# Moving weight casts, mixing-weight loads and the memory norm to other stages of a decoder layer

### Which function is being tuned?

```python
xn = rms_norm(h, norm_mix_g)
ca, cb, q, k, v, gl = split(xn @ w_in)
y_conv = conformer_conv(ca, cb, ...)          # 31 taps, layer norm, silu, 1024 channels
y_attn = sliding_window_gqa(q, k, v, ...) @ w_attn_out
g = sigmoid(gl)
merged = g[0] * y_conv + g[1] * y_attn
h = h + merged @ w_mix_out                    # 2048 x 2048 by 2048 x 2048
h = h + memory_cross_attention(rms_norm(h, norm_x_g), rms_norm(mem, norm_mem_g), ...)   # 256 memory rows
h = h + hierarchical_moe(rms_norm(h, norm_moe_g), ..., w_gu, w_dn)                      # 32 experts, top 2
```

### Which lines change?

Casts: 6 instead of 5 for each convolution column, 3 for each of the four blocks of the convolution's norm (none before), 1 instead of 4 for each tile of the mixing stage; the other stages keep theirs. That makes 48 + 12 + 9 + 32 + 48 and leaves 11 to the mixing stage. The buffers of the mixing weights, of the first merged tiles and of the residual are allocated before the memory stage, which now issues their loads; the store of the last merged tiles is waited for there instead of at the end of the gate stage. The norm of the memory rows moves into the gate stage. SyncE's order of loads in the mixing stage changes: merged tiles four ahead, residual tiles issued after the norm's store.

```diff
 def stage_conv: pool_prog
             for c in range(8):
-                self.precast(5, taps, 4 * c)
+                self.precast(6, taps, 4 * c)
                 self.ring_to(2 * c + RING + 2)
 def stage_conv_norm:
+        def pool_prog():
+            for n in range(4):
+                self.precast(3, silu_done, 8 * n)
 def stage_c:
+        MEM_AT = (8, 24)
         def sp_prog():
-            sp.dma_start(out=self.mt[:], in_=I['mem'][0:128, :]).then_inc(self.s_mem_loaded[0], 16)
+            sp.dma_start(out=mt[:], in_=I['mem'][0:128, :]).then_inc(mem_loaded, 16)
             for jp in range(KC // 2):
+                if jp == 1:
+                    sp.wait_ge(mem_norm, 3)
+                    sp.dma_start(out=mt[:], in_=I['mem'][128:256, :]).then_inc(mem_loaded, 16)
...
-            for b in range(2):
-                sp.wait_ge(mg_stored[b], 16 * KC // 4)
+        def act_mem(m):
+            act.wait_ge(mem_loaded, 16 * (m + 1))
+            act.activation(out=ms[m][:], in_=mt[:], func=AF.Square, accum_out=ssq[:]).then_inc(mem_norm, 1)
+            act.wait_ge(mem_norm, 3 * m + 1)
+            act.activation(out=sd[:], in_=ssq[:], func=AF.Sqrt, bias=self.epsc, scale=1.0 / D).then_inc(mem_norm, 1)
+            act.wait_ge(mem_rstd, m + 1)
+            act.activation(out=ms[m][:], in_=mt[:], func=AF.Copy, scale=rstd[:]).then_inc(mem_norm, 1)
         def act_prog():
             for i in range(4 * KC):
+                if i in MEM_AT:
+                    act_mem(MEM_AT.index(i))
 def stage_m:
+        def load_wmix(cg):
+            pool.dma_start(out=self.wmix[cg][:].rearrange("p k c -> p (k c)"), in_=I['w_mix_out'][cg]).then_inc(self.wmix_loaded[cg], 16)
         def sp_prog():
-            sp.dma_start(out=mt[1][:], in_=I['mem'][128:256, :]).then_inc(self.s_mem_loaded[1], 16)
+            for b in range(2):
+                sp.wait_ge(self.s_mg_stored[b], 16 * KC // 4)
+            for t in range(3):
+                sp.dma_start(out=self.mgt[t][:].rearrange("p k t -> p (k t)"), in_=self.mergedS[t]).then_inc(self.mgt_loaded[t], 16)
+                sp.dma_start(out=self.h[t][:], in_=I['x'][t * 128:(t + 1) * 128, :]).then_inc(self.x_loaded[t], 16)
         def pool_prog():
+            load_wmix(0)
+            load_wmix(1)
             self.ring_to(N_CH)
+            load_wmix(2)
+            load_wmix(3)
         def act_prog():
-            for m in range(2):
-                act.wait_ge(self.s_mem_loaded[m], 16)
...
 def stage_d:
         def pool_prog():
-            for cg in range(4):
-                pool.dma_start(out=wmix[cg][:].rearrange("p k c -> p (k c)"), in_=I['w_mix_out'][cg]).then_inc(wmix_loaded[cg], 16)
...
             for i in range(NT):
-                self.precast(4 if i < NT - 1 else N_CASTS, m_full, done('o', i, 0))
+                self.precast(1 if i < NT - 2 else N_CASTS, m_full, done('o', i, 0))
         def sp_prog():
-            for t in range(3):
-                sp_mgt(t)
-                sp_x(t)
             sp.dma_start(out=wrt[:], in_=I['w_rt'].rearrange("p (k c) -> p k c", k=KC)).then_inc(wrt_loaded, 16)
+            sp_x(3)
+            sp_x(4)
+            sp_mgt(3)
             for i in range(NT + 1):
-                if i + 3 < NT:
-                    sp_mgt(i + 3)
-                    sp_x(i + 3)
+                if i + 4 < NT:
+                    sp_mgt(i + 4)
                 if i > 0:
                     sp_hn(i - 1)
+                if 0 < i < NT - 4:
+                    sp_x(i + 4)
```

More of the change, by code:

```diff
@@ L45 @@
 M_PE_HEAD = 2
+NH, NG3 = 5, 3
 OFF_CA, OFF_CB, OFF_Q, OFF_K, OFF_V, OFF_G = 0, 1024, 2048, 3072, 3200, 3328
@@ L65, in sems, with sb, sbs @@
         return [self.nc.alloc_semaphore("%s%d" % (name, i)) for i in range(n)]
[L67 to L71, removed]
+    def sb(self, es, name, shape, dt, side='left'):
+        return es.enter_context(self.nc.sbuf_tensor("s_" + name, shape, dt, side=side))
+    def sbs(self, es, name, n, shape, dt, side='left'):
+        return [self.sb(es, "%s%d" % (name, i), shape, dt, side) for i in range(n)]
     def ps(self, es, name, shape, dt=F32):
@@ L134, in build @@
         self.consts(ces)
+        self.ring_es = ExitStack()
+        self.wr = self.sbs(self.ring_es, "wr", RING, [128, KC, 128], BF16, 'right')
         with ExitStack() as es:
-            self.wr = self.sbs(es, "wr", RING, [128, KC, 128], BF16)
             self.stage_a(es)
@@ L143, in build @@
             self.stage_c()
+        with ExitStack() as es:
+            self.stage_d_buffers(es)
             self.stage_m()
-        with ExitStack() as es:
             self.stage_d(es)
@@ L330, in stage_m @@
         pe, act, dve, pool, sp, I = self.pe, self.act, self.dve, self.pool, self.sp, self.I
-        kxT, vx, memnT = self.kxT, self.vx, self.memnT
+        kxT, vx, ms = self.kxT, self.vx, self.ms
         les = ExitStack()
[L333 to L341, removed]
+        memnT = self.sb(les, "memnT", [128, KC, MEM], BF16, 'right')
+        sqk = self.sb(les, "sqk", [128, MEM], BF16, 'right')
+        rk = self.sb(les, "rk", [128, MEM], F32, 'right')
+        xkgs = self.sb(les, "xkgs", [128, 1], F32, 'right')
         pTm = self.ps(les, "pTm", [128, D], BF16)
@@ L349, in stage_m @@
         m_dve = self.sem('m_dve')
-        A_HEAD, D_HEAD, P_HEAD = 6, 5, M_PE_HEAD
+        A_HEAD, D_HEAD, P_HEAD = 0, 3, M_PE_HEAD
+        def load_wmix(cg):
+            pool.dma_start(out=self.wmix[cg][:].rearrange("p k c -> p (k c)"), in_=I['w_mix_out'][cg]).then_inc(self.wmix_loaded[cg], 16)
         def sp_prog():
-            sp.dma_start(out=mt[1][:], in_=I['mem'][128:256, :]).then_inc(self.s_mem_loaded[1], 16)
+            for b in range(2):
[3 more added lines that the diff above has]
+                sp.dma_start(out=self.h[t][:], in_=I['x'][t * 128:(t + 1) * 128, :]).then_inc(self.x_loaded[t], 16)
         def pool_prog():
+            load_wmix(0)
+            load_wmix(1)
             self.ring_to(N_CH)
+            load_wmix(2)
+            load_wmix(3)
         def act_prog():
-            for m in range(2):
-                act.wait_ge(self.s_mem_loaded[m], 16)
[L364 to L370, removed]
             for hh in range(XH):
@@ L383, in dve_prog @@
             for m in range(2):
-                dve.wait_ge(m_act, 3 * m + 2)
-                dve.reciprocal(out=rstd[:], in_=sd[:]).then_inc(m_dve, 1)
                 dve.wait_ge(m_pe, m + 1)
@@ L398, in pe_prog @@
             for m in range(2):
-                pe.wait_ge(m_act, 3 * m + 3)
+                pe.wait_ge(self.mem_norm, 3 * m + 3)
                 if m > 0:
-                    pe.wait_ge(m_dve, 2 * m)
+                    pe.wait_ge(m_dve, m)
                 for kc in range(KC):
@@ L404, in pe_prog @@
                 i.then_inc(m_pe, 1)
-            pe.wait_ge(m_dve, 4)
+            pe.wait_ge(m_dve, 2)
             for hh in range(XH):
@@ L429, in stage_m @@
         self.mem_es.close()
+        self.ring_es.close()
         self.stage_end()
@@ L587, in dve_prog @@
                     dve.tensor_tensor(out=tmp[c % 2][:], in0=tmp[c % 2][:], in1=rs[:], op=ALU.mult).then_inc(n_dve, 1)
+        pool_prog()
         pe_prog()
@@ L866, in stage_c @@
         self.mem_es = ExitStack()
-        self.memnT = self.sb(self.mem_es, "memnT", [128, KC, MEM], BF16)
-        self.mt = self.sb(self.mem_es, "mt0", [128, D], F32)
-        self.s_mem_loaded = self.sems('m_mem_loaded', 2)
+        self.ms = ms = self.sbs(self.mem_es, "ms", 2, [128, D], BF16, 'right')
+        mg = self.sbs(self.mem_es, "mg", 2, [128, NT, 2, 128], BF16, 'right')
+        mt = self.sb(self.mem_es, "mt", [128, D], F32, 'right')
+        mem_loaded = self.sem('c_mem_loaded')
+        self.mem_norm = mem_norm = self.sem('c_mem_norm')
+        mem_rstd = self.sem('c_mem_rstd')
+        MEM_AT = (8, 24)
         les = ExitStack()
-        mg = self.sbs(les, "mg", 2, [128, NT, 2, 128], BF16)
+        ssq = self.sb(les, "ssqM", [128, 1], F32)
+        sd = self.sb(les, "sdM", [128, 1], F32)
+        rstd = self.sb(les, "rstdM", [128, 1], F32)
         s0 = self.sbs(les, "s0", 2, [128, 512], F32)
@@ L946, in dve_prog @@
                 nb = i % 2
+                if i in MEM_AT:
+                    m = MEM_AT.index(i)
+                    dve.wait_ge(mem_norm, 3 * m + 2)
+                    dve.reciprocal(out=rstd[:], in_=sd[:]).then_inc(mem_rstd, 1)
                 dve.wait_ge(proj, 4 * i + 3)
@@ L960, in stage_c, with stage_d_buffers @@
         self.stage_end(merged, 4 * KC)
+    def stage_d_buffers(self, es):
+        self.gate = self.sbs(es, "gate", 2, [128, NT], F32)
+        self.Mall = self.sb(es, "Mall", [128, NT, 2, NE], F32)
+        self.idxf = self.sb(es, "idxf", [128, NT, 2], F32)
+        self.carry = self.sb(es, "carry", [128, NE], F32)
+        self.idxi = self.sb(es, "idxi", [128, NT, 2], I32)
+        self.d_es = ExitStack()
+        self.wmix = self.sbs(self.d_es, "wmix", 4, [128, KC, 512], BF16)
```

(15 more changed lines are left out.)

### Where does the old version spend its time?

How to read it: one execution, slowest core, us unless ns; L and a number is a source line. 1 busy time by engine, 2 the same in 40 slices (tenths; PEclk the granted TensorE clock), 3 DMA queues, 4 the chain that set the end, 5 groups by cost and what they waited for, 6 DMA issues and landing times.

```text
span 3825.9 us, 42789 instructions; the slowest of 8 cores (3778.9 to 3825.9 us)
## 1 busy us (share of the span) xinstructions
PE 2834.3 (74%) x14585; PEld 1400.2 (37%) x14847; DVE 1111.1 (29%) x1454; ACT 842.6 (22%) x1697; POOL 589.3 (15%) x669
## 2 busy tenths in 40 slices
PE   3899994885559999999475566983478886988810
PEld 2344441432224444444243333552234443444400
DVE  5210114235541111111132233552223332323334
ACT  5000015455541111111132222431011111111100
POOL 0000000002221112111000000002122322222220
PEclk9999997986669999999787788985789998999965
DMA  8899960869999999999789898311997799898878
GB/s 226 99 110 110 116 83 0 103 79 111 111 110 127 127 126 131 127 127 124 148 152 141 154 145 112 118 50 33 279 287 225 248 282 299 233 280 263 278 256 288
DMA packets 105257, 614.04 MB, mean 160 GB/s; under 512 B 28103, under 2 KB 44615, under 8 KB 75856
## 3 DMA queue, kind: packets, MB, share of 16 engines
q0 software_dynamic: 62448, 465.71, 69.4%
q1 hardware_dynamic: 42608, 145.56, 12.3%
HBM read 1023.24 MB, written 251.41 MB: 333 GB/s over the span
## 4 chain that ended last, share of the span: by engine, by line
PE 57%; DMA 23%; DVE 6%; ACT 5%; issue 5%; another core or an unknown queue 4%; POOL 0%; DVEq 0%; SPq 0%; ACTq 0%; POOLq 0%
DMA s_wgu<-wguB,s_widx 12%; PE p_psC L480 6%; PE p_psG L923 6%; PE p_psG L918 5%; PE p_PM L1136 5%; PE p_psGt L1794 4%; PE p_psUp L1794 3%; DMA y<-s_htH 3%; PE p_psQ L656 3%; PE p_psA L466 3%; ACT s_P L809 3%; PE p_psB L471 3%; PE p_psYa L931 3%; PE p_psYc L928 3%
## 5 line engine op out<-in xcount | busy, mean ns | idle before, releaser
L1794 PE MATMUL p_psGt<-s_wgu,s_XeT 128*128 x986 | 272.1, 434 | 139.2 <-DMA s_wgu<-wguB,s_widx 123.0
L1136 PE MATMUL p_PM<-s_wmix,s_mgt 128*128 128x512 bf16 x994 | 249.8, 406 | 156.7 <-DMA s_mgt<-mergedS 112.6
L1809 PE MATMUL p_psY<-s_wdn,s_actT 128*128 x966 | 227.8, 386 | 25.0 <-DMA s_wdn<-wdnB,s_widx 21.8
L923 PE MATMUL p_psG<-s_xnT,s_wr 128*128 128x512 bf16 x1002 | 232.6, 382 | 10.2 <-DMA s_wr<-w_ring 9.0
L918 PE MATMUL p_psG<-s_xnT,s_wr 128*128 128x512 bf16 x1000 | 231.2, 381 | 3.2 <-DVEq L91 2.0
L1794 PE MATMUL p_psUp<-s_wgu,s_XeT 128*128 x988 | 226.8, 379 | 1.1
L480 PE MATMUL p_psC<-s_u,s_diag 128*128 128x512 bf16 x968 | 214.5, 378 | 16.1 <-DVE s_u L510 14.8
L1877 DVE TENSOR_TENSOR s_hact<-p_psUp,s_sg 128x512 bf16<-128x512 f32 x63 | 43.6, 692 | 592.0 <-PE p_psUp L1794 592.0
L1794 PEld LDWEIGHTS p_psGt<-s_wgu,s_XeT 128*128 128x128 bf16 x1008 | 108.3, 109 | 279.2 <-issue 202.1
L1136 PEld LDWEIGHTS p_PM<-s_wmix,s_mgt 128*128 128x128 bf16 x1024 | 104.1, 104 | 288.4 <-issue 189.6
L949 DVE TENSOR_TENSOR s_s<-p_psYc,s_s 128x512 f32<-128x512 f32 x64 | 44.3, 692 | 523.3 <-PE p_psYc L928 523.3
(11 more groups left out here) (289 smaller groups left out, 4100.3 us busy)
## 6 DMA issues: line engine op xcount, KB each, us to landing
wguB<-w_gu POOLq DMA_DIRECT2D x128, 1024.0 KB, 22.4
s_wr<-w_ring POOLq DMA_DIRECT2D x82, 512.0 KB, 8.8
wdnB<-w_dnA POOLq DMA_DIRECT2D x32, 1024.0 KB, 27.9
ysS<-s_ye SPq DMA_DIRECT2D x63, 512.0 KB
s_xtA<-x SPq DMA_DIRECT2D x16, 1024.0 KB, 8.3
s_hD<-x SPq DMA_DIRECT2D x16, 1024.0 KB, 48.6
h2S<-s_hD SPq DMA_DIRECT2D x16, 1024.0 KB, 28.3
s_htH<-h2S SPq DMA_DIRECT2D x16, 1024.0 KB, 7.5
```

What stands on the lines that cost most here:

```text
L923: m = pe.matmul(psG1[nb][:], wg1[:, kc, :], xnT[:, kc, ns], start=(kc == 0), stop=(kc == KC - 1))
L1136: m = pe.matmul(out[:], mgt[t % NG3][:, kc, :], wmix[cg][:, kc, :], start=(kc == 0), stop=(kc == KC - 1))
L1794: m = pe.matmul(ps[:], XeT[i % 2][:, kc, :], wgu8[:, bass.ds(off + 2 * (kc * 2 * DE + o), 2 * DE)].bitcast(BF16), start=(kc == 0), stop=(k ...
L1809: m = pe.matmul(psY[n % 3][:], actT[i % 2][:, fc, :], wdn8[:, bass.ds(off + 2 * (fc * D + cg * 512), 1024)].bitcast(BF16), start=(fc == 0) ...
```

### How fast was the old version?

| | us |
|---|---|
| time, median of 3 runs | 3868.23 (3825.37 to 3898.44) |
| time of the profiled execution | 3826.99 |
| its span on the slowest core | 3825.9 |
| spans of the 8 cores | 3778.9 to 3825.9 |
| TensorE busy | 2834.3 (74%) |
| VectorE busy | 1111.1 (29%) |
| ScalarE busy | 842.6 (22%) |
| GpSimd busy | 589.3 (15%) |

### What was expected?

The prediction took DMA queues and TensorE to limit the kernel in turn where the change acts. Gains of 185 us less a 25 us upstream charge gave -160 us from 3868, forecast as 3705 us, range 3640 to 3770.

### What happened to the run time?

Run time went down by 3.3%.

| | before | after |
|---|---|---|
| time, median us | 3851.65 (3825.37 to 3898.44) | 3723.02 (3705.62 to 4038.13) |
| ratio, 95% interval | | 0.9673 (0.957 to 0.9776) |
| time of the profiled execution | 3826.99 | 3729.01 |
| its span, slowest core | 3825.9 | 3728.0 |
| TensorE busy | 2834.3 | 2875.3 |

The pages are of different cores (4 before, 6 after), and some matmul records are missing before, so the rise in TensorE's busy time is not one of work.

A forecast was written before the change was run, and what follows sets the result against it.

The forecast's parts named there:

- 145 us from the casts in eight gaps: Mixing stage, eight gaps between passes: 405 us against 260 us without casts, so casts cost about 145 us, taken as removed.
- the five waits for merged tiles (112.6 us): Mixing stage: TensorE waits 112.6 us for merged tiles behind weight casts; at one cast per tile they were expected on time.
- 40 us at the start of the mixing, with part given back: Memory and mixing stages: 19.0 us, about 5 us and half of 39.2 us saved, the delayed value projection giving part back.
- 19.0 for the memory norm: Memory stage: TensorE's 19.0 us wait for the normalized memory was to go.
- 5 for the last store: Memory stage: about 5 us of waiting for the last store of merged tiles was to go.
- half of 39.2: Mixing stage: of 39.2 us waiting for mixing weights, half counted as gain, since two weights ahead of ring chunks delay the value projection.
- 25 us of ring waits upstream: Attention core and gate stage, both full: casts arriving late there stall the weight ring, charged at 25 us.
- The reckoning at 9.45 us for a cast: Upstream stages: a 1 MB cast takes 9.45 us at 111 GB/s; some 40 us overrun the convolution, some 20 us its norm.
- The strongest way to no gain: Convolution to gate stage: DMA engines limit, 20 casts (189 us) return as ring waits, about 3870 us; within 2% had chance 0.07.

### Why the prediction came out right in sign and size, and which of its terms did not

**The result and its cause.** The kernel went from 3851.65 to 3723.02 us, ratio 0.9673 (0.957 to 0.9776). 3705 us was forecast, with a range of 3640 to 3770. The forecast lies 18 us from the measured time, and 37 us from the measured gain (163 us off 3868 against 126): the kernel before came out at 3851.65 us and not at the 3868 counted from, and a charge of 25 us that did not fall due hid part of what the other terms had too much. That part of the closeness is luck. The main cause is the one that the forecast named: 20 of the 31 casts of expert weights taken out of the mixing stage, where they held up what SyncE's queue carries: loads of merged and residual tiles, and stores. The stretch from the last gate matmul to the first expert matmul fell from 897.5 to 790.5 us. With the casts put back in the changed kernel it was 879.5 us, with the casts moved alone in the old kernel 824.5 us at a ratio of 0.9727 (0.9626 to 0.9828): the casts carry 73 to 89 of the 107 us.

**145 us from the casts in eight gaps: mis-sized.** The forecast took the whole excess over 32.5 us in eight gaps of the mixing stage for the casts' price. The eight gaps fell from 405.2 to 284.7 us, so 120.5 us went. Of what stays above 260 us, the seventh and eighth gap hold a stall of 32 us behind the first scatter of token indices (8 indirect DMAs of 4-byte elements), less a little as the other gaps are now 31.6 us. The step that failed is that the whole excess goes with the casts; the new kernel pays 32 us there for something else. With that scatter issued 58 us later the stall moved with it, from 2200 to 2240 us (19.14 us busy in 40, then 37.10) to 2260 to 2300 us (37.26, then 9.74). Whether the kernel before paid for this too is open. The last of its long gaps, 52.2 us, has a standstill of 17.9 us, 34 us after its own first scatter, and the profile puts it down to a merged tile:

```profile
2385.80 1.01 PE L1136 MATMUL p_PM<-s_wmix,s_mgt 128*128 128x512 bf16 x2 [17.93 <-DMA s_mgt<-mergedS]
```

So it is one of the five waits for merged tiles (112.6 us) that the forecast counted. That tile was asked for at 2326.69 us, behind the last two casts and ahead of the scatter's DMAs, and its load landed 58.9 us later. Window of core 4 at that place:

```profile
2360.00:2385.00 25.00, 7.88 (x37) 3.38 (x35) 4.42 (x13) 5.60 (x9) 0.00 (x0) 0.74 1.02 66
```

The DMA share was 1.02 at 66 GB/s, less than the 111 GB/s of casts at the same share, which speaks for the scatter; the two were not separated on the old kernel. Three other gaps of 74 to 75 us there are gone.

**40 us at the start of the mixing, with part given back: 29 us came.** On core 4 the first pass of the router's matmuls starts at 1969.43 instead of 1997.98 us. The memory norm's wait of 19.0 us is gone, and the key matmuls start 15 us earlier, but the value projection then waits 23.8 us for weight chunks behind two mixing weights, so that the first mix matmul comes only 3.5 us sooner behind the gate stage (72.5 us instead of 76). What was won is that all four mixing weights are then there: 2.5 us of waits instead of 39.2. With the value chunks put first, the mixing began 58 us behind the gate stage, waited 26.2 us for mixing weights, and the router's first pass came 8 us later than in the changed kernel; the whole stretch was 803 us, 12.5 us more. So the order chose which matmuls waited: what the value chunks won at the start of the mixing was lost again by the first pass. The terms that the forecast added up here (19.0 for the memory norm, 5 for the last store, half of 39.2) make 44 us and not 40; the 5 us were not measured apart.

**25 us of ring waits upstream: none came.** The reckoning at 9.45 us for a cast was sound. The convolution's DMA share went from 0.93 to 1.00 (480 to 550 us), its norm's from 0.00 to 1.03, and that of the stretch before the attention core from 0.33 to 0.84. The overrun ended ahead of the core. The gate stage began at 1142 us against 1140, and its wait for a ring chunk was 6.7 us against 9.0. No more ring waits came of it, though a chunk's median time to landing rose from 8.8 to 22.6 us. The strongest way to no gain, all 189 us coming back as ring waits, failed here.

**Not in the forecast: 16 us given back behind the mixing.** From the last mix matmul to the first expert matmul it takes 185.5 us instead of 169.5. On core 4 the last indirect DMA of the final scatter lands 49.43 us after its issue instead of 27.50:

```profile
2644.97 27.50 DMA tab<-s_cst,s_idxi
```

```profile
2513.13 49.43 DMA tab<-s_cst,s_idxi
```

(before, then after, from the chains of core 4). Before, the eight cores came to this point in two groups, cores 1, 2, 5 and 7 at 2608 to 2622 us and the others at 2645 to 2657 us; after, cores 0 to 5 come together at 2505 to 2523 us, and all six take 65 to 80 us from the last issue to the arrival of the gathered table. Before, the group that came first took 68 to 75 us and the one that came later 42 to 52 us, so what is gone is the short wait of the later group. That cores hinder one another there would fit; against it, cores 6 and 7 of the changed kernel come 22 to 49 us behind the others and still take 65 and 70 us. It was not tested and stays open.

**The sum on core 4.** 28.6 us at the first pass, 120.5 us to the ninth, 10.6 us lost from there to the fifteenth (190.2 us became 200.8), 30 us lost behind it: 108 us, where 160 us were forecast with none of the last two. The times of other executions put the gain at 126 us.

### What carries over to other kernels?

When background transfers share the DMA engines with a stage's own loads, count them by stage: their duration at full share, the stage's length, and its free share. Put them where the engines are empty, and let a prefetch ring carry the overrun. Here 20 casts of 9.45 us moved into stages with a share of 0.00 to 0.93, and the stage behind them began 2 us later. Price a gap of another shape (52 us beside three of 74 us) by itself: it need not have the same cause, and in the new schedule another transfer can take its place, as the scatter did with 32 us.

When a wait is exchanged by reordering one queue, add up the bytes ahead of the later consumer first: two orders of the same weight chunks and mixing weights differed by 14.5 us at the first consumer and by up to 12.5 us, the other way, at the end.

### What did the runs show of the hardware?

Behind eight indirect DMAs of 4-byte elements, issued within 10 us, TensorE, VectorE and ScalarE of core 4 stood still together twice, 23 and 47 us after the first issue; TensorE was idle 8.40 and 10.94 us, VectorE 14.81 and 17.48 us, and 32 us were lost in all. The form differs: core 6 of the same execution stood once in mid-run, for 27.3 us, and with the scatter issued 58 us later core 4 stood once, 29.00 us, 41 us behind the first issue; with the value chunks first, TensorE's longest wait on core 4 in the 84 us behind the first issue was 3.0 us. The last 8 of the 32 indirect DMAs need 49.43 us to land behind the last issue, with the DMA share at 0.00.

TensorE stood for 8.40 us inside a run of 32 equal matmuls, marked "issue", so nothing that it computes with was late. The Trainium skill, "Runtime: NRT & Kernel Launch", Instruction fetch mechanics, says that each sequencer fetches its next page of instructions through a DMA queue of its own and that the cost is mostly hidden. A fetch held up in the DMA engines would look like this, and then it was not hidden. The runs show little of it: in the stop of 29.00 us three packets of the instruction queues took 3.5% of the 16 engines' 28 us (2276 to 2304 us), about 16 us in all, where three in the 76 us before took 0.3%, under 4 us; in the changed kernel the one such packet from 2199 to 2236 us took 0.2%. So the fetch stays an inference.

During the stall the DMA share of core 4 is 1.06 at 47 GB/s (2200 to 2240 us). The Trainium skill, "DMA: Bandwidth & Descriptors", Specifications, puts the line rate at transfers of 512 B or more and says that smaller ones become read-modify-write. The time is not in the small packets themselves, though: only 16 of the 167 packets of that window are under 512 B, and the loads and stores of SyncE's queue hold 77.8% of the engines with 1.02 MB. Behind the last scatter 256 small packets took 0.3% of the engines (2504 to 2563 us), and the landing still came 49.43 us after the issue. What slows the large packets, and that landing, is open.

A cast from HBM to HBM with 1 MB written takes about 9.45 us of a core's 16 DMA engines, and kept that rate in the attention core (111 GB/s at share 0.97 to 1.00) before and after. Filling the DMA engines to 1.03 did not lengthen the compute in the convolution's norm: TensorE 33.97 us in 80 against 33.98, VectorE 43.07 against 43.04.
